# The look-ahead of a further expert tile moved from the last fixed tile into the overflow branch

**Profile.** How to read it: one execution, slowest core, us unless ns; L and a number is a source line. 1 busy time by engine, 2 the same in 40 slices (tenths; PEclk the granted TensorE clock), 3 DMA queues, 4 the chain that set the end, 5 groups by cost and what they waited for, 6 DMA issues and landing times.

```text
span 696.6 us, 13799 instructions
## 1 busy us (share of the span) xinstructions
PE 653.4 (94%) x5898; PEld 441.1 (63%) x5898; DVE 261.2 (37%) x547; ACT 137.4 (20%) x314; POOL 160.1 (23%) x188
## 2 busy tenths in 40 slices
PE   3899999999999999999989999999999889999886
PEld 3557555646446776544579786967687658756742
DVE  5310099920034884332368512022112111212067
ACT  6112210111146674211231010000010001001013
POOL 6127950720014541031104200000000000001050
PEclk9999999999999999999999999999999999999998
DMA  9995860606967303093197998969999999999884
GB/s 321 391 331 78 253 242 1 242 0 255 319 228 308 122 2 123 0 360 153 58 366 254 344 389 296 390 239 368 388 391 355 388 379 372 391 392 407 357 284 171
DMA packets 51025, 186.52 MB, mean 268 GB/s; under 512 B 7537, under 2 KB 9994, under 8 KB 46609
## 3 DMA queue, kind: packets, MB, share of 16 engines
q1 hardware_dynamic: 43408, 163.18, 63.3%
q0 software_dynamic: 7440, 22.37, 10.2%
q10 hardware_dynamic: 112, 0.04, 0.0%
HBM read 163.33 MB, written 22.31 MB: 267 GB/s over the span
## 4 chain that ended last, share of the span: by engine, by line
PE 83%; DMA 10%; issue 2%; DVE 1%; ACT 1%; POOL 1%; SPq 0%; POOLq 0%; ACTq 0%; DVEq 0%
PE bank L1939 17%; PE bank L1638 12%; PE bank L1762 10%; PE bank L1966 5%; PE bank L1957 5%; PE bank L1701 5%; DMA slots<-in_w_ada 4%; PE bank L1643 4%; PE bank L1581 4%; DMA slots<-in_moe_w_down 3%; PE bank L1947 3%; PE bank L1599 3%; PE bank L1796 2%; DMA scratch_yd<-re 2%; PE bank L1920 2%
## 5 line engine op out<-in xcount | busy, mean ns | idle before, releaser
L1939 PE MATMUL bank<-rc,rb 128*64 128x108 f32 (+6 forms) x1536 | 91.4, 260 | 7.7 <-issue 5.0
L1939 PEld LDWEIGHTS bank<-rc,rb 128*64 128x64 f32 (+1 forms) x1536 | 89.8, 148 | 8.2 <-issue 4.8
L1638 PE MATMUL bank<-ra,slots 128*128 128x512 f32 x192 | 83.3, 594 | 0.4 <-DVE ra L938 0.4
L1762 PE MATMUL bank<-slots,rc 128*128 128x512 f32 x160 | 69.9, 593 | 0.0
L1638 PEld LDWEIGHTS bank<-ra,slots 128*128 128x128 f32 x192 | 36.2, 190 | 45.6 <-issue 44.6
L1522 POOL COPY gi<-ridx 128x1 uint32<-128x1 uint32 x16 | 3.9, 243 | 228.9 <-PE bank L1920 216.5
L953 DVE SCALAR_TENSOR_TENSOR re<-re,cwT 128x670 f32<-128x670 f32 x60 | 52.3, 944 | 0.0
L1762 PEld LDWEIGHTS bank<-slots,rc 128*128 128x128 f32 x160 | 29.9, 190 | 34.9 <-issue 34.9
L608 ACT ACTIVATE rb<-bank 128x512 f32<-128x512 f32 (+1 forms) x64 | 30.3, 524 | 109.5 <-PE bank L1638 49.7
L1405 POOL TENSOR_TENSOR mod<-mod,vecT 128x8 f32<-128x8 f32 (+1 forms) x8 | 19.6, 2452 | 127.3 <-ACT mod L608 127.2
L1278 DVE TENSOR_TENSOR re<-re,bank 128x256 f32<-128x256 f32 (+7 forms) x22 | 8.0, 367 | 103.4 <-PE bank L1939 103.4
(11 more groups left out here) (317 smaller groups left out, 889.5 us busy)
## 6 DMA issues: line engine op xcount, KB each, us to landing
slots<-in_w_ada SPq DMA_DIRECT2D x10, 2048.0 KB, 13.0
slots<-in_moe_w_gate SPq DMA_DIRECT2D x8, 2048.0 KB, 12.7
rb<-in_moe_w_gate SPq DMA_DIRECT2D x8, 2048.0 KB, 15.2
slots<-in_moe_w_up SPq DMA_DIRECT2D x8, 2048.0 KB, 16.1
slots<-in_moe_w_down SPq DMA_DIRECT2D x8, 2048.0 KB, 16.3
rb<-in_moe_w_up SPq DMA_DIRECT2D x8, 2048.0 KB, 15.1
rb<-in_moe_w_down SPq DMA_DIRECT2D x8, 2048.0 KB, 13.9
scratch_yd<-rb SPq DMA_DIRECT2D x1, 7680.0 KB, 21.2
```

The costliest lines, as they stand in the source:

```text
L1638: ins = mm(b[:, :], w[:, k, m * P:(m + 1) * P], hT[:, k, 0:NLAT], start=k == 0, stop=k == KD - 1)
L1762: ins = mm(b[:, :], mT[:, k, i * P:(i + 1) * P], wo[k // 4][:, k % 4, 512 * hf:512 * hf + 512], start=k == 4, stop=k == 3)
L1939: ins = mm(bank[q + h][a * m:a * m + m, f * n:f * n + n], w[:, k, o:o + m], rows[:, k, 0:n], start=k == 0, stop=k == KD - 1)
```

**Starting point.**

- time, median of 3 runs: 698.76 us (696.51 to 701.02)
- span of the profiled execution, its own time: 696.6 us
- TensorE matmul busy: 653.4 us, 94% of the span
- VectorE, ScalarE, GpSimd busy: 261.2, 137.4, 160.1 us
- bytes moved, mean rate: 186.52 MB, 268 GB/s
- mean granted TensorE clock: 0.987

**Computes.**

```python
def grouped_moe(h, w_router, b_router, w_gate, w_up, w_down):
    t = h.reshape(B * L, D)
    aff = jax.nn.sigmoid((t @ w_router).astype(jnp.float32))
    ...
    gate = jnp.sum(jax.nn.one_hot(idx, N_EXPERTS, dtype=jnp.float32) * wsel[..., None], axis=1)
    hid = jax.nn.silu(jnp.einsum('td,edf->tef', t, w_gate)) * jnp.einsum('td,edf->tef', t, w_up)
    y = jnp.einsum('tef,efd->td', hid * gate[:, :, None].astype(hid.dtype), w_down)
    return y.reshape(B, L, D)
```

**Patch.** On the last fixed tile TensorE no longer transposes the rows of tile 16, and ScalarE and VectorE no longer copy them; GpSimd no longer gathers tiles 16 and 17 during tiles 14 and 15, and no longer waits for them ahead of the final gathers. Inside the branch that runs if there is an overflow tile, a new function `ahead` does these steps first. TensorE's wait for the two copies at the end of tile 15 goes too.

```diff
--- before.py
+++ after.py
@@ -383,7 +383,8 @@
         if not (isinstance(n, int) and n <= 0):
             eng.wait_ge(S[s] if isinstance(s, str) else s, n)
 
-    def over_tiles(eng, body, over_body=None):
+    def over_tiles(eng, body, over_body=None, ahead=None):
+
 
 
         for n in range(NE):
@@ -392,6 +393,7 @@
                 eng.wait_ge(S["oi_ready"], 1)
                 more = eng.value_load(oi[0:1, 0:1], min_val=0, max_val=MAXOV)
         with eng.If(more > 0):
+            ahead()
             (over_body or body)(NE // 2, 0)
             with eng.If(more > 1):
                 (over_body or body)(NE // 2, 1)
@@ -849,7 +851,8 @@
                     sc.activation(gs2[:, 2 * h:2 * h + 2], halves(bank[2 + h], n)[:, :, P:n], ACT.Silu)
                 sc.activation(halves(gs[:, b, 2 * c * h:], c), halves(bank[2 + h], n)[:, :, 0:c],
                               ACT.Silu).then_inc(S["silu_done"], 1)
-            xt_out(i + b, 1 - b)
+            if turn(i, b) != NE - 1:
+                xt_out(i + b, 1 - b)
             if turn(i, b) == WTILE - 1:
                 act.wait_ge(S["more_xt"], 1)
                 sc.activation(xt[:, 1 - b, :, P:P + EXTRA], bank[0][:, 0:256].rearrange("p (k n) -> p k n", k=KD),
@@ -867,7 +870,7 @@
         xt_out(0, 0)
         act.wait_ge(S["xt_full"], 2)
         sc.activation(xt[:, 0, 4:8, 0:P], bank[1][:, :].rearrange("p (k n) -> p k n", k=4), ACT.Copy).then_inc(S["xt_evac_d"], 1)
-        over_tiles(act, tiles)
+        over_tiles(act, tiles, ahead=lambda: xt_out(NE // 2, 0))
 
 
         sc.activation(ss[:, 1, 0:1], ss[:, 1, 0:1], ACT.Sqrt)
@@ -1331,7 +1335,7 @@
             v.scalar_tensor_tensor(out[:, w:w + n], bank[5][:, 0:n], tab_at(right[0], 1), scale[:, w:w + n],
                                    ALU.mult, ALU.mult).then_inc(S["y_right"], 1)
 
-        over_tiles(dve, tiles)
+        over_tiles(dve, tiles, ahead=lambda: xt_out(NE // 2, 0))
 
 
         def mean_square(c):
@@ -1534,6 +1538,8 @@
         emptied(pool, "table")
 
         def tiles(i, b):
+            if turn(i, b) in (NE - 2, NE - 1):
+                return
             pool.wait_ge(S["xt_full"], i * 4 + (2 * b + 2))
             gather(b, i * 2 + (2 + b))
             if turn(i, b) == WTILE - 2:
@@ -1545,10 +1551,17 @@
             pool.wait_ge(xg_in[b], i * 16 + 32)
             pool.sem_inc(S["xg_seen"], 1)
 
-        over_tiles(pool, tiles, overflow)
+        def ahead():
+            for b in range(2):
+                pool.wait_ge(S["xt_full"], 2 * NE - 2 + 2 * b)
+                gather(b, NE + b)
+            for b in range(2):
+                pool.wait_ge(xg_in[b], 16 * (NE // 2 + 1))
+
+        over_tiles(pool, tiles, overflow, ahead)
 
         for b in range(2):
-            pool.wait_ge(xg_in[b], 16 * (NE // 2 + 1))
+            pool.wait_ge(xg_in[b], 16 * (NE // 2))
         pool.wait_ge(S["moe_stored"], 1)
         for c in range(TT):
             for k in range(2):
@@ -1995,7 +2008,9 @@
                 gate_up(6, weights(i, b, 1), rows, n)
             if turn(i, b) == 0:
                 table()
-            xT(i + b, 1 - b, 0)
+            last = turn(i, b) == NE - 1
+            if not last:
+                xT(i + b, 1 - b, 0)
             if turn(i, b) == 1:
                 pe.wait_ge(S["sel_ready"], 1)
                 pe.wait_ge(S["y_left"], 1)
@@ -2016,7 +2031,8 @@
                     pe.wait_ge(S["hid_done"], i * 4 + (2 * b + h + 1))
                     ins = nc.tensor.transpose(bank[6 + h][:, 0:P], hid[:, b, P * h:P * h + P], ident)
                 ins.then_inc(S["hidT_full"], 1)
-            xT(i + b, 1 - b, 1)
+            if not last:
+                xT(i + b, 1 - b, 1)
             if turn(i, b) == WTILE - 1:
                 pe.wait_ge(S["xt_evac_a"], i * 2 + (b + 2))
                 pe.wait_ge(S["more_in"], 16)
@@ -2056,14 +2072,18 @@
             else:
                 down_halves(bank[4], wd, ht, 0, 256, (0, 2, 1, 3), later).then_inc(S["y_full"], 1)
                 down_halves(bank[5], wd, ht, 256, 256, (0, 2, 1, 3), None).then_inc(S["y_full"], 1)
-            if turn(i, b) >= NE - 1:
+            if turn(i, b) >= NE:
                 pe.wait_ge(S["xt_evac_a"], i * 2 + (b + 2))
                 pe.wait_ge(S["xt_evac_d"], i * 2 + (b + 2))
 
         for hf in range(2):
             xT(0, 0, hf)
         keep_warm(4)
-        over_tiles(pe, tiles)
+        def ahead():
+            for hf in range(2):
+                xT(NE // 2, 0, hf)
+
+        over_tiles(pe, tiles, ahead=ahead)
         for c in range(TT):
             if c >= FIRST:
                 pe.wait_ge(fy_in[c], 32)
```

**Estimate beforehand.** TensorE is busiest, but weights and stores bind where the change acts. The smaller of two gains at the tail's inputs, 2.6 us, counts: 698.8 less 2.6 is 696.2 us, 8 times in 10 between 692.9 and 699.4.

**Effect.** Run time went down by 0.67%.

| | before | changed |
|---|---|---|
| time, median (6 runs each, same chip) | 699.25 us (696.51 to 701.02) | 693.76 us (691.91 to 695.47) |
| ratio, 95% interval | | 0.9933 [0.9908, 0.9959] |
| span of the profiled execution | 696.6 us | 693.7 us |
| bytes moved | 186.52 MB | 185.47 MB |

The kernel became 0.67% faster, 4.7 us by the ratio, with an interval of 0.41 to 0.92%, or 2.9 to 6.4 us; the two medians lie 5.5 us apart. The profiled execution of the changed kernel took 695.47 us, the slowest of its six, so its span shows less of the gain.

What follows compares the result with a forecast made beforehand.

Steps and rivals of the forecast that it cites:

- The path that the prediction named: Second-last tile's store lands 14.05 us after 648.04; only then start the final gathers, landing at 678.98; sums and stores to 696.6.
- two full queues delay each other: Gathers at about 631 and 643, transfer engines saturated: their 1.05 MB delay everything landing behind by 2.5 to 3.3 us.
- the prediction's doubt: Transfer queues: little is gained where the slowest ring is not the one relieved; no size or chance given.
- the transposes and copies were off the path: Last tile: copies on ScalarE and VectorE off the path; without eight transposes the down projection follows 1.0 us sooner.
- The last tile's own result: Tail's second input: gains as much as the first or more, TensorE starting that tile up to 2.7 us earlier.
- the store's landing: Store that releases the tail: without 1.05 MB ahead of it, the tail's first input comes about 2.6 us sooner.
- The rival, a fall of the clock: Last tile's down projection: idle gap halves the clock, 7.03 us takes 7 us more, 703 us; no separate chance given.
- The faster gate projection: Last tile: if it runs at a clock above the 0.86 of 650 to 662, another 1 us is gained.

**Why the forecast direction and path were right, and the size was too small.**

The prediction was 696.2 us, a gain of 2.6 us with a range of 692.9 to 699.4. The measured 693.76 us lies in the range, but that range also held no gain at all, so lying in it says little. The gain was 4.7 us (interval 2.9 to 6.4), near twice the forecast. The path that the prediction named: two gathers of rows that nothing uses delay the store of the second-last expert tile's result, and only when this store has landed does GpSimd gather the rows for the final sums, which set the end.

**The main cause is the transfer of the two gathers' 1.05 MB.** The transfer engines are busy for 98% of the stretch between 430 us and the landing of that store, and 1.05 MB of unused rows stood in their queues ahead of it. With the two gathers alone put back into the changed kernel it took 697.43 us, beside 697.35 us for the kernel before: the whole gain was gone. With the same two gathers cut to 16 rows it took 694.20 us, a ratio of 0.9947, with the same instructions and waits on GpSimd. Bytes and the number of rows were not told apart.

**That two full queues delay each other was right.** The gathers are issued by GpSimd and the weights and stores by SyncE, and the bytes of one moved the landing of the other: the store landed at 662.09 us in the kernel before, at 658.19 us in the changed one and at 662.86 us with the gathers back. So the prediction's doubt, that little is gained where the queues' slowest ring is not the one relieved, did not come true. The Trainium skill's page "DMA: Bandwidth & Descriptors", section "Queues, rings and completion order", says that each transfer engine takes turns between the queues that have work for it. The traces agree as far as the sharing goes, as these landings moved by 3.9 and 4.7 us; the turns themselves are not seen in them. Some 1.5 us of each shift is older than the gathers: by 480 us, ahead of any of them, the two executions with the later landing had moved some 0.55 MB less, the kernel before after a fall of TensorE's clock at 432 us, where the same matmuls took 5.36 us instead of 3.67.

**That the transposes and copies were off the path was right.** With them alone put back the kernel took 692.84 us, a ratio of 0.9947 to the kernel before, so the gain stayed. The transposes take 1.0 us of TensorE there too, but behind them it waits 2.30 us for rows that GpSimd gathers after the store has landed. The last tile's own result is early either way. Its start came 2.60 us sooner, with up to 2.7 us forecast, but the wait for its gate weights gave only 1.00 us of that (2.66 to 1.66 us); the rest was there when that wait began, mostly as TensorE no longer waited 1.12 us for the down weights of the tile before.

**The term that was mis-sized is the store's landing.** The prediction took 2.6 us for it, from 1.05 MB at the 412 and 317 GB/s of two short stretches. In the profiled pair it came 3.9 us earlier, some 2.4 us without the lag of 1.5 us, but many runs gave more: over the three kernels without a full gather (the changed one, the one with the transposes back and the one with 16 rows) the mean ratio was 0.9942, 4.0 us. Bytes over the rate of the whole stretch before the landing, 372 GB/s, are 2.8 us. With each gather issued three times, 3.15 MB more than in the changed kernel, the time was 702.33 us, 1.0061 of the kernel before, and the mean cost over three pairs is 2.8 us a pair, as the bytes say. So the size by bytes was near right on the average over three pairs, and the first pair measured more: 4.2 us, against 2.1 us on the average for each further one, a difference at the edge of the intervals. What makes it was not isolated. The granted clock goes the same way: its mean over the runs was 0.991 to 0.992 in those three kernels and 0.988 to 0.989 with one pair. Among runs of one kernel 0.001 less clock went with some 0.3 us more, so by estimate about 1 us of the 4.2 goes with the clock; which is cause and which effect no run shows. The last 0.6 us or so of the changed kernel's own 4.7 us over the 4.0 us mean are inside its interval.

**The rival, a fall of the clock in the gap that the transposes had filled, did not come there.** The gap did not open: in the changed kernel the down projection follows the gate and up projections without an idle time. It took 7.13 us, as against 7.03 us, and the granted clock from 658.5 to 665.6 us was 1.00. A fall came elsewhere in the profiled execution: TensorE had waited 2.23 us for gathered rows ahead of the last sums, the granted clock over their first 3.4 us was 0.56, most of it at the lower level of 1.2 GHz, and four matmuls took 3.46 us where they took 1.98 us at 2.4 GHz. So 1.5 us of what the earlier landing had gained was given back in the tail.

**The faster gate projection did not set the end.** The prediction held another 1 us possible if the last tile ran above the clock of 0.86. It did: the projections took 11.63 us instead of 13.29. But the last sums waited for the gathered rows, not for this tile, and a kernel with the slow tile (13.29 us, with each gather doubled) and one with the fast tile (11.63 us, gathers put back once) spent 34.1 and 35.4 us from the store's landing to the end. The 1.4 us between them are those of the first sums, 1.98 and 3.42 us. The tile's speed bought nothing.

**What to carry to other kernels.**

Where transfers are the full resource, look for work done one step too far ahead: it costs nothing on the engine that issues it, and its bytes still delay whatever lands behind them, also on another engine's queue. Size such a saving first by bytes over the rate of the whole saturated stretch, not of the few microseconds around the change (here 2.8 us a pair of gathers, the measured mean over three pairs, though the first pair measured 4.2). Before two profiles are compared where the change acts, see whether they already differ ahead of it. Put back the bytes and the compute separately to see which was paid for. Before pricing compute that a change removes, find the last wait behind it; if another input lands later, its time is not on the path.

**What the runs showed of the hardware.**

The rate of the saturated stretch was 372 to 377 GB/s from 430 us to the landing of the second-last tile's store, over the profiles of all kernels here, and 412 and 419 GB/s from 631 to 643 us in the kernels before and after. The Trainium skill's page "HBM Reference", section "Specifications (TRN2)", gives about 425 GB/s for one core that streams alone and 358 GB/s as a core's share when both cores of a pair stream. The short stretch comes near the first figure, and the mean of the long one, with loads, row gathers and stores mixed, lies between the two.

A wait of TensorE was followed by a lower granted clock in some places and not in others: 0.67 over the 3.4 us after a wait of 2.66 us in the kernel before (gate projection), 0.56 over 3.4 us after a wait of 2.23 us in the changed kernel (sums), and 1.00 in the same sums after a wait of 2.54 us with the gathers of 16 rows. The gate projection at 1.00 followed a wait of 2.68 us in the kernel with the two gathers put back (11.63 us instead of 13.29), and the fall at 432 us in the kernel before followed one of only 0.73 us. The length of the wait in front did not tell which:

```profile
649.60:653.00 3.40, 3.40 (x52) 3.40 (x54) 0.00 (x0) 0.00 (x0) 0.00 (x0) 0.67 0.97 405
```

```profile
675.30:677.10 1.80, 1.80 (x4) 0.85 (x5) 1.77 (x3) 0.36 (x2) 0.00 (x0) 1.00 0.94 378
```

```profile
650.65 11.63 PE L1947 MATMUL bank<-rc,rb 128*64 128x104 f32 x256 [2.68 <-DMA rb<-in_moe_w_gate]
```

The first is the kernel before, the second the kernel with gathers of 16 rows, in both of which the clock stands third from the end; the third is the gate projection with the two gathers put back. The fall at 432 us also reached the transfers: the weight load behind it was issued 1.7 us later than in the changed kernel's execution, and 0.55 MB less had moved by 480 us.
